# Last down projection of the last pass: tile 0 four panels ahead, its normalisations two per chunk of tile 1

### What does this kernel compute?

```python
def rmsnorm(x, g):
    x32 = x.astype(jnp.float32)
    y = x32 * lax.rsqrt(jnp.mean(x32 * x32, axis=-1, keepdims=True) + EPS)
    return (y * g.astype(jnp.float32)).astype(x.dtype)
...
    h = rmsnorm(x, norm_ffn_g[l])
    x = x + (jax.nn.silu(h @ w_gate) * (h @ w_up)) @ w_down
return rmsnorm(x, final_norm_g)          # d_model 2048, d_ff 5632
```

### What was edited?

Pass 0 keeps its order. In pass 1 the last four panels, not three, are used first for tile 0 and then for tile 1. The ones matmul of tile 0 comes behind the sum of tile 1's chunk (4, 1), six chunks before the end, and its 1/rms right behind the square of that chunk (in pass 0 now behind the square of chunk (5, 1), before it was that of (6, 0)). Two normalisations of tile 0 then follow each of tile 1's last six chunks.

```diff
-LAST_DOWN = tile_order(8, 3)
+
+AHEAD = [3, 4]
+LAST_DOWN = [tile_order(8, n) for n in AHEAD]
...
-                    for i, t in (LAST_DOWN if gi == LAST else PLAIN):
+                    for i, t in (LAST_DOWN[p] if gi == LAST else PLAIN):
...
-                            if gi == LAST and (i, t, cc) == (5, 1, 1):
+                            if gi == LAST and (i, t, cc) == (8 - AHEAD[p], 1, 1):
                                 stat("fin", p, 0)
...
-                        for nn, (i, t, cc) in enumerate(out_groups(LAST_DOWN)):
+                        for nn, (i, t, cc) in enumerate(out_groups(LAST_DOWN[p])):
...
                             square(xR[:, t, oc, :], T, "fin", p, t, oc)
-                            if (i, t, cc) == (6, 1, 0):
+                            if (i, t, cc) == (8 - AHEAD[p], 1, 1):
                                 rstd_of("fin", p, 0)
...
-                    order = out_groups(LAST_DOWN if gi == LAST else PLAIN)
+                    order = out_groups(LAST_DOWN[p] if gi == LAST else PLAIN)
...
                             add_square(T, "fin", p, tt, 2 * j + dd)
-                        if t == 1 and (i, cc) in ((6, 1), (7, 0)):
+                        if p == 0 and t == 1 and (i, cc) in ((6, 1), (7, 0)):
                             for _ in range(4):
+                                to_y(p, 0, ahead.pop(0))
+                        if p == 1 and t == 1 and i >= 5:
+                            for _ in range(2):
                                 to_y(p, 0, ahead.pop(0))
```

### Where does the old version spend its time?

One profiled execution on the slowest core, in us unless ns is written; L12 is line 12 of the kernel. 1 busy time (PEld: TensorE's weight loads), 2 busy tenths in 40 slices (PEclk: granted clock), 3 DMA queues, 4 the chain that ended last, 5 costly groups with the idle time before them and its releaser, 6 DMA issues.

```text
span 2842.1 us, 36501 instructions; the slowest of 8 cores (2826.1 to 2842.1 us)
## 1 busy us (share of the span) xinstructions
PE 2771.3 (98%) x13596; PEld 1314.5 (46%) x13596; DVE 1033.0 (36%) x1653; ACT 545.2 (19%) x1036; POOL 132.4 (5%) x250
## 2 busy tenths in 40 slices
PE   6999899999999999999999999999999999999996
PEld 2566445444444444444444444444444444444443
DVE  4645143532322333123244653362221222212236
ACT  4301244620000111000143023460000000000012
POOL 2000000000000000000000000000000000000000
PEclk9999999999999999999999999999999999999998
DMA  9899966643444555443479446144444434444343
GB/s 233 134 152 185 193 165 167 151 78 65 89 74 82 109 114 118 72 81 63 82 164 228 69 92 154 58 90 75 74 80 79 79 66 83 75 77 81 65 78 130
DMA packets 64732, 305.91 MB, mean 108 GB/s; under 512 B 7344, under 2 KB 8496, under 8 KB 38448
## 3 DMA queue, kind: packets, MB, share of 16 engines
q0 software_dynamic: 37344, 242.53, 46.9%
q1 hardware_dynamic: 27216, 61.04, 6.7%
HBM read 492.06 MB, written 26.21 MB: 182 GB/s over the span
## 4 chain that ended last, share of the span: by engine, by line
PE 94%; DMA 4%; DVE 1%; issue 0%; ACT 0%; POOL 0%; DVEq 0%; ACTq 0%; POOLq 0%; SPq 0%
PE ps L517 57%; PE ps L706 21%; PE ps L671 4%; PE ps L648 4%; PE ps L538 4%; DMA xst<-x 2%; PE ps L471 1%; DMA wsl<-w_v 1%; PE ps L496 1%; DMA wsl<-w_a 1%; DVE xT L966 1%; PE ps L484 1%; PE ps L508 0%; PE ps L447 0%; PE ps L634 0%
## 5 line engine op out<-in xcount | busy, mean ns | idle before, releaser
L517 PE MATMUL ps<-hT,wsl 128*128 128x512 bf16 x6656 | 1442.0, 380 | 0.0
L517 PEld LDWEIGHTS ps<-hT,wsl 128*128 128x128 bf16 x6656 | 650.5, 98 | 785.2 <-issue 3.9
L706 PE MATMUL ps<-ym,wsl 128*128 128x512 bf16 x2816 | 609.3, 380 | 0.0
L706 PEld LDWEIGHTS ps<-ym,wsl 128*128 128x128 bf16 x2816 | 275.4, 98 | 332.8 <-issue 1.1
L906 ACT ACTIVATE sgt<-sgt 128x512 f32<-128x512 f32 x176 | 110.6, 630 | 1379.8 <-DVE sgt L1200 1379.8
L1225 DVE TENSOR_TENSOR xT<-ps,xT 128x512 f32<-128x512 f32 x192 | 132.8, 692 | 440.4 <-PE ps L706 440.4
L1200 DVE TENSOR_TENSOR sgt<-ps,rstd 128x512 f32<-128x512 f32 x176 | 121.8, 692 | 469.6 <-PE ps L517 463.7
L1211 DVE TENSOR_TENSOR ym<-ps,sgt 128x512 bf16<-128x512 f32 x176 | 121.7, 692 | 339.3 <-PE ps L517 339.3
L517 PE MATMUL ps<-ym,wsl 128*128 128x512 bf16 x1024 | 224.8, 383 | 12.3 <-DVE xT L1138 12.3
L958 DVE TENSOR_TENSOR sqacc<-sqacc,sq 128x512 f32<-128x512 f32 (+1 forms) x255 | 170.4, 669 | 10.3 <-ACT sq L740 5.2
L517 PEld LDWEIGHTS ps<-ym,wsl 128*128 128x128 bf16 x1024 | 100.5, 98 | 134.8 <-issue 16.8
(11 more groups left out here) (109 smaller groups left out, 1041.6 us busy)
## 6 DMA issues: line engine op xcount, KB each, us to landing
wsl<-w_gate POOLq DMA_DIRECT2D x44, 1024.0 KB, 8.4
wsl<-w_up POOLq DMA_DIRECT2D x44, 1024.0 KB, 8.1
xst<-x SPq DMA_DIRECT2D x128, 256.0 KB, 5.4
wsl<-w_down POOLq DMA_DIRECT2D x32, 1024.0 KB, 9.3
wsl<-w_out POOLq DMA_DIRECT2D x16, 1024.0 KB, 11.0
y<-xT SPq DMA_DIRECT2D x32, 512.0 KB, 7.1
wsl<-w_down POOLq DMA_DIRECT2D x16, 768.0 KB, 6.5
xT<-x POOLq DMA_DIRECT2D x16, 512.0 KB, 34.8
```

Source lines behind the costliest of these rows:

```text
L517: m = pe.matmul(ps[:, b, :], lhsT=w[:, k, cc * 128:(cc + 1) * 128], rhs=src[:, k, :], start=(k == 0), stop=(k == KC - 1))
L706: m = pe.matmul(ps[:, b, :], lhsT=w[:, k * PW + cc * 128:k * PW + (cc + 1) * 128], rhs=hid[t][:, k, :], start=(k == 0), stop=(k == nf - 1))
```

### What were the times without the change?

| what | us |
|---|---|
| time, median of 3 runs | 2846.63 |
| the runs | 2844.29, 2846.63, 3111.02 |
| profiled execution, its own time | 2843.62 |
| its span, slowest core (core 1) | 2842.1 |
| spans of the cores | 2826.1 to 2842.1 |
| TensorE matmuls busy | 2771.3 (98%) |
| VectorE busy | 1033.0 (36%) |
| ScalarE busy | 545.2 (19%) |
| share of VectorE's L966 (`to_y`) in the chain of waits | 0.7% |

### What was predicted before the run?

The prediction took VectorE to bound the last pass's end. Gains of 2.2 and 2.7 us less a 1.1 us wait made 3.8; 2845.5 less about 3.9 gave 2841.6 us, range 2838.5 to 2845.3.

### What happened to the run time?

About level: a run takes 0.22% less time than it did.

| what | before, us | after, us |
|---|---|---|
| time, median of 13 runs each | 2846.63 | 2841.11 |
| profiled execution, its own time | 2843.62 | 2838.27 |
| its span, slowest core (core 1 in both) | 2842.1 | 2836.7 |
| end of the last down projection matmul, core 1 | 2817.62 | 2815.44 |
| end of the last normalisation, core 1 | 2839.06 | 2833.33 |

The ratio of the times is 0.9978, with a 95% interval of 0.9969 to 0.9986: 6.2 us less, between 4.0 and 8.8. It compares undisturbed runs alone, which is why it isn't the ratio of the two medians. By the mark of two per cent that is "the same"; it is small and clear of noise.

What follows compares the result with a forecast made beforehand.

Steps and rivals of the forecast that it cites:

- 2.2 + 2.7 - 1.1: Last pass's end, us: final run starts 2.2 earlier, four more normalisations hidden save 2.7, waiting for tile 1's 1/rms costs 1.1.
- VectorE, not TensorE, bounds the end: End of last pass: TensorE's last regular matmul ends at 2817.62 us, VectorE normalises from 2823.08 to 2839.06, for 15.98 us.
- it would be ready in time: Last pass, tile 0: the first 1/rms should be ready before the first normalisation wants it; no size given.
- Two normalisations per chunk fit under a chunk of sums: Tile 1's sums, last pass: eviction, add and two normalisations take VectorE 2.53 us per chunk, against 2.63 us of TensorE.
- The forecast start of the final run: Behind the last add: the final run of normalisations starts near 2820.9 us, 2.2 us earlier than 2823.08.
- The forecast's way to the other side: Last chunks: two normalisations don't fit, evictions slip, tile 1's 1/rms comes over 4 us late; ends near 2848 us.
- Four more hidden, less the wait: Last pass: twelve normalisations under tile 1's sums, not eight, save 2.7 us; VectorE then waits 1.1 us for tile 1's 1/rms.
- The ones matmul might take 1.02 us in place of 2.05: Tile 1's ones matmul, after a shorter pause, might take nearer 1.02 us than 2.05, giving back about 1 us.
- The stores give no new limit: End of the last pass: stores start earlier and are more spread, so no new limit was expected there.

### Why was the prediction right?

**The outcome.** 2841.6 us was forecast, 2841.1 measured, in the range. The mechanism was right too. That the time agrees to half a microsecond is luck: the two comparisons of the whole change give 6.2 and 3.9 us less than before. The forecast took off "about 3.9 us", though its own terms, 2.2 + 2.7 - 1.1, add up to 3.8.

**The main cause.** The gain is made in VectorE's tail, the time from the end of the last down projection matmul to the end of the last normalisation. It fell from 21.44 to 17.89 us, 3.55 us, on all cores of the first comparison's traces but one (17.78). It splits into 2.15 us for the earlier start of the normalisations behind the last add (the final run), mostly because two normalisations per chunk no longer hold up the last evictions as bundles of four did, plus 2.55 us for four normalisations fewer in it, less a new wait of 1.15 us for tile 1's 1/rms.

**VectorE, not TensorE, bounds the end: right.** Behind the last matmul, the 24 normalisations of the final run alone took VectorE 15.98 us. An earlier 1/rms of tile 0 is not the gain by itself: with the normalisations left in two bundles of four it shortened the tail by 0.51 us only. The forecast that it would be ready in time held too, at 2803.41 us (2802.78 + 0.63) for a first use at 2803.88.

**Two normalisations per chunk fit under a chunk of sums: right.** The forecast was 2.53 us of VectorE against 2.63 of TensorE. In the trace the evictions go on every 2.59 us, and the last starts 0.18 us behind its matmul, where bundles of four had it 3.21 us behind. The forecast start of the final run, about 3.3 us behind the last matmul (5.5 before), was measured at 3.31. With the same eight normalisations hidden, but two per chunk, the tail was 19.29 us, and with two bundles of four 20.93: the spreading is worth 1.64 us by itself, and the 0.51 us of tile 0's lead of four panels makes up the rest of the 2.15. The forecast's way to the other side, that the two don't fit and the time ends near 2848 us, didn't come. Its price doesn't follow either: a 1/rms of tile 1 that comes 4 us late adds 4 us to 2841.6, not 6.4.

**Four more hidden, less the wait: right in kind, a little high.** Forecast were 2.7 less 1.1 us, measured 2.55 less 1.15. Breaking the run of 24 into 4 and 16 takes 2.74 + 10.69 = 13.43 us, where 20/24 of 15.98 would be 13.32. With rounding this makes the forecast tail gain 3.8 us and the measured 3.55. Hiding ten in place of twelve took the wait away and left the tail at 17.97 us against 17.89, so the last two are worth almost nothing as long as the ones matmul takes 2.05 us, and the wait is real.

**The ones matmul might take 1.02 us in place of 2.05: left open, and rightly.** This is tile 1's sum over channels, in front of its 1/rms. In three traces, two of the whole change and one of it without its part in pass 0 (24 cores), it took 1.10 us on four cores, which gave tails of 16.93 or 16.94 us; it took 1.95 on one and about 2.05 on the other nineteen. Over all five traces with the same pause before it, those with eight and with ten hidden included, it took 1.10 us on 13 of 40 cores. So this term was worth a weight between a sixth and a third on each core.

**The stores give no new limit: right.** The span ends 3.37 us behind the last normalisation on the slowest core, 3.04 before; over the cores of the two traces of the first comparison this is 2.99 to 4.07 us before and 3.04 to 3.99 after.

**What was not forecast: how much the rest of the kernel moves.** The first comparison gave 6.2 us, of which the tail explains 3.55. In the two traces the slowest core was 2.2 us ahead at 585 us already, where nothing had changed, while over all eight cores the last matmul ended 2.7 us later on average than before. The part of the change in pass 0 alone gave a ratio of times of 1.0002 (0.9992 to 1.0011). In a later comparison, cores at a mean granted clock of 0.99 or more were 3.9 us faster with the whole change and 4.1 without its part in pass 0, give or take 0.6 and 0.7. That the remainder is run to run spread fits all of this. It is not shown for the first comparison's own runs, whose interval begins at 4.0 us, above the tail's 3.55, and a gain of half a microsecond elsewhere isn't excluded.

### What carries over to other kernels?

Where a kernel ends on an engine that works behind the last sums, put its movable work between the last items in shares that fit into one item's time, not in bundles: a bundle delays the last item by what it overruns. Hide work only until the next dependency takes over. Here that was the second tile's 1/rms, 3.8 us of matmul, Ln and Exp, which six left over operations cover; two more hidden were worth 0.08 us, and 1.04 us only on the few cores where that matmul ran at the upper clock. And measure such a tail in the trace, from the last sum's end: from core to core it repeats to 0.02 us, but for the time of that one matmul, while the time of the slowest of eight cores has a standard deviation of over 2 us.

### What did the runs show of the hardware?

**The clock behind a short pause isn't settled by the length of the pause.** In front of tile 1's ones matmul TensorE was idle for 3.54 us on every core of five kernels, and before that it had been busy throughout the down projection. The pair of records then took 1.10 us on 13 of the 40 cores, 1.95 on one and 2.04 or 2.05 on 26. On core 7 of the change without its part in pass 0, where the pair took 1.10 us, the windows show the granted clock still at its upper level, 2.4 GHz:

```profile
2843.20:2844.90 1.70, 0.00 (x0) 0.01 (x1) 1.70 (x4) 0.00 (x0) 0.00 (x0) 1.00 0.31 125
2844.90:2846.10 1.20, 1.10 (x2) 0.29 (x2) 1.20 (x3) 0.00 (x0) 0.00 (x0) 1.00 0.89 365
```

On core 1 of the kernel after, where it took 2.05, the clock had fallen to the lower level, 1.2 GHz, at the end of the pause:

```profile
2817.20:2818.90 1.70, 0.00 (x0) 0.00 (x0) 1.70 (x4) 0.00 (x0) 0.00 (x0) 0.91 0.37 147
2818.90:2820.00 1.10, 1.02 (x2) 0.50 (x2) 1.10 (x2) 0.00 (x0) 0.00 (x0) 0.50 0.83 339
```

Behind pauses of 5.2 or 5.7 us, all of 24 cores in three kernels had 2.04 or 2.05 us. The Trainium skill, "TensorE: Matmul & The Clock Gate", Part 1, says that the gate judges activity in windows that run freely and don't start with the kernel's work. By that rule equal pauses can end at either clock, and the traces agree.

**Pairs of cores at a lower clock.** In the comparison of the kernel before, the whole change and the change without its part in pass 0, cores 0 and 1, 2 and 3, and so on, showed a mean clock near 0.983 together and took about 29 us longer (before: 2863.9 us against 2835.3). In one execution of the whole change, windows put it into the first 210 us. Core 2, of such a pair:

```profile
0.00:200.00 200.00, 176.92 (x902) 90.88 (x903) 88.35 (x172) 57.23 (x127) 22.89 (x45) 0.84 0.83 159
600.00:1480.00 880.00, 880.00 (x4079) 399.90 (x4078) 264.70 (x394) 105.14 (x173) 33.98 (x64) 1.00 0.46 89
```

and core 1 in the same execution:

```profile
0.00:200.00 200.00, 175.30 (x1065) 98.68 (x1066) 101.06 (x193) 60.25 (x134) 24.66 (x49) 0.97 0.93 175
```

Core 2 got through 902 matmuls in that stretch, core 1 through 1065, with 159 against 175 GB/s from the DMA. Later both run at full clock. Late data doesn't explain it: TensorE was busy for 176.92 us on core 2 and for 175.30 on core 1, so core 2 didn't wait longer, its matmuls ran slower. In the window from 50 to 210 us core 2 had a granted clock of 0.81, was busy for all of the 160.00 us and got through 862 matmuls; core 1 had 0.99, was busy for 158.55 us and got through 1027. From 210 to 300 us both are at 1.00. On cores 3, 6 and 7, the others at the lower mean, the clock is 0.81 from 50 to 200 us too. An estimate from these rows: 0.18 less clock over 160 us is 29 us, which is the whole difference. What makes the clock of a pair fall, the runs don't show.
